# Last pass of a fused transformer layer: a convolution tap moved to ScalarE and GpSimd, and a ring of eight PSUM banks

**Profiler page.** How to read it: one execution, slowest core, us unless ns; L and a number is a source line. 1 busy time by engine, 2 the same in 40 slices (tenths; PEclk the granted TensorE clock), 3 DMA queues, 4 the chain that set the end, 5 groups by cost and what they waited for, 6 DMA issues and landing times.

```text
span 2404.5 us, 45573 instructions; the slowest of 8 cores (2380.0 to 2404.5 us)
## 1 busy us (share of the span) xinstructions
PE 2139.4 (89%) x14006; PEld 1050.6 (44%) x14006; DVE 1375.8 (57%) x2346; ACT 1402.3 (58%) x2318; POOL 605.6 (25%) x717
## 2 busy tenths in 40 slices
PE   4668878998799988999899998999999999998888
PEld 2434324443354434444454444544445444553333
DVE  3455674468736686367834588255772456712484
ACT  4345435465446656467674687746878468883451
POOL 2221472115501162013600045010450002400031
PEclk9889989999999999999999999999999999999999
DMA  8866988747685344634445444463434633334234
GB/s 169 166 172 165 174 179 172 199 118 200 143 220 166 119 141 130 190 96 155 131 136 179 121 140 117 136 191 113 133 112 129 186 110 107 104 108 143 80 129 132
DMA packets 133656, 349.31 MB, mean 145 GB/s; under 512 B 15440, under 2 KB 22352, under 8 KB 133008
## 3 DMA queue, kind: packets, MB, share of 16 engines
q1 hardware_dynamic: 120032, 305.07, 41.6%
q0 software_dynamic: 13392, 41.33, 11.2%
HBM read 337.20 MB, written 48.76 MB: 161 GB/s over the span
## 4 chain that ended last, share of the span: by engine, by line
PE 50%; DVE 14%; issue 12%; POOL 10%; DMA 7%; ACT 6%; SPq 1%; DVEq 0%; POOLq 0%; ACTq 0%
PE dd L731 16%; PE dd L1111 11%; PE dd L1046 6%; POOL SCR L712 5%; PE dd L874 4%; DMA kept_d<-WR 4%; DVE SCR L1621 4%; PE dd L1067 3%; DVE SCR L1624 3%; PE dd L926 3%; DVE HT L1443 2%; ACT PT L1344 1%; POOL SCR L709 1%; POOL SCR L656 1%; POOL XS L676 1%
## 5 line engine op out<-in xcount | busy, mean ns | idle before, releaser
L731 PE MATMUL dd<-HT,WR 128*128 128x512 bf16 (+1 forms) x3648 | 859.3, 384 | 90.6 <-DVE SCR L1624 77.4
L731 PEld LDWEIGHTS dd<-HT,WR 128*128 128x128 bf16 x3648 | 342.9, 99 | 515.9 <-issue 170.1
L1344 ACT ACTIVATE PT<-dd 128x1024 bf16<-128x1024 f32 (+2 forms) x387 | 365.7, 959 | 140.5 <-PE dd L1046 83.4
L1111 PE MATMUL dd<-SCR,WR 128*128 128x512 bf16 x1408 | 341.8, 382 | 6.0 <-DVE SCR L1624 4.0
L1358 ACT ACTIVATE SCR<-dd,VEC 128x512 f32<-128x512 f32 x352 | 272.0, 774 | 66.9 <-PE dd L731 63.0
L1621 DVE SCALAR_TENSOR_TENSOR SCR<-dd,VEC,SCR 128x511 f32<-128x511 f32 x352 | 261.6, 743 | 81.6 <-ACT ZZ L1359 79.9
L1046 PE MATMUL dd<-QTA,KR 80*128 80x512 bf16 x896 | 270.1, 383 | 18.7 <-ACT SCR L1344 7.4
L1624 DVE SCALAR_TENSOR_TENSOR SCR<-dd,VEC,SCR 128x510 f32<-128x510 f32 x352 | 263.5, 749 | 38.2 <-DVE SCR L1621 1.8
L1180 ACT ACTIVATE SCR<-XT 128x512 bf16<-128x512 f32 x128 | 80.6, 630 | 284.6 <-DVE XT L1450 274.4
L607 POOL TENSOR_TENSOR SCR<-SCR 128x512 f32<-128x512 f32 x64 | 83.6, 1306 | 645.8 <-DVE SCR L1464 645.7
L1329 ACT ACTIVATE SCR<-SCR 128x512 f32<-128x512 f32 x176 | 111.4, 633 | 212.5 <-POOL SCR L709 211.5
(11 more groups left out here) (139 smaller groups left out, 2555.8 us busy)
## 6 DMA issues: line engine op xcount, KB each, us to landing
WR<-kept_d SPq DMA_DIRECT2D x241, 512.0 KB, 4.2
WR<-kept_d SPq DMA_DIRECT2D x104, 352.0 KB, 3.4
XS<-xT SPq DMA_DIRECT2D x112, 256.0 KB, 4.4
WR<-kept_d SPq DMA_DIRECT2D x84, 256.0 KB, 3.4
kept_d<-WR SPq DMA_DIRECT2D x36, 512.0 KB, 7.6
WR<-w_up POOLq DMA_DIRECT2D x33, 512.0 KB, 8.8
XT<-xT SPq DMA_DIRECT2D x64, 256.0 KB, 4.8
yT<-OST SPq DMA_DIRECT2D x64, 256.0 KB, 4.5
```

The costliest lines, as they stand in the source:

```text
L731: mm = pe.matmul(PSB[bank][:, 0:cols], wt[:, k, cc * 128:(cc + 1) * 128], src[:, k, 0:cols], start=(k == 0), stop=(k == KC - 1))
L1111: mm = pe.matmul(PSB[bank], wt[:, k % 11, :], ACTT[:, k, :], start=(k == 0), stop=(k == NC - 1))
L1344: act.activation(PT3[m % 3][:, 0:end], DD[m % 2][:, 0:end], AF.Exp, scale=0.125).then_inc(a_pt, 1)
```

**Old kernel.**

| | us |
|---|---|
| median of 3 runs | 2404.36 (2399.55 to 2407.43) |
| the profiled execution, span of its slowest core (core 3) | 2404.5 |
| spans of the 8 cores | 2380.0 to 2404.5 |
| PE busy | 2139.4 (89%) |
| ACT busy | 1402.3 (58%) |
| DVE busy | 1375.8 (57%) |
| POOL busy | 605.6 (25%) |
| last pass: first up-projection matmul of gate 0 starts | 2267.34 |
| last pass: carry additions (L709) follow each other every | 4.09 |
| last pass: last product (L1662) starts | 2367.08 |

**Computes.**

```python
D_MODEL, SEQ, BATCH, D_FF, CONV_WIDTH = 1024, 4096, 8, 2816, 3

def _conv_ffn(h, w_up, conv_w, conv_b, w_down):
    up = h @ w_up                      # 1024 -> 5632, the gate half and the value half
    C = up.shape[-1]
    rhs = conv_w.reshape(CONV_WIDTH, 1, C).astype(up.dtype)
    up = lax.conv_general_dilated(up, rhs, window_strides=(1,), padding=[(CONV_WIDTH - 1, 0)],
                                  dimension_numbers=('NWC', 'WIO', 'NWC'),
                                  feature_group_count=C) + conv_b
    gate, val = up[..., :D_FF], up[..., D_FF:]
    return (jax.nn.silu(gate) * val) @ w_down

# in reference(): x = x + _conv_ffn(_rms_norm(x, norm_ffn_g), w_up, conv_w, conv_b, w_down)
```

**Modification.** Three things, all in the last stretch alone. Value half: ScalarE makes a second product from PSUM, the chunk times its second tap, into a scratch tile (`TAP`, in space of the finished queries), GpSimd adds that to the value tile, shifted by one column, between its carry addition and its multiplication, and VectorE adds only the remaining tap. The ring has eight PSUM banks in place of three, in the order 5, 6, 7, 0, 1, 2, 3, 4; from the fourth entry on these banks must be free of the cross-attention's output. ScalarE's copies of the last two columns (`ZZ`) are left out, as no tile follows.

```diff
--- before.py
+++ after.py
@@ -206,6 +206,11 @@
     return units, entries, order
 
 
+def ring_banks(i):
+
+    return (5, 6, 7) if i + 1 < NT else (5, 6, 7, 0, 1, 2, 3, 4)
+
+
 def first_norms(t):
 
     return 8 * t + 8 if t < 2 else 15 + t
@@ -318,6 +323,8 @@
     COS, SIN = f32(9408, 512), f32(9920, 512)
     SQM = bf(10432, 1024).rearrange("p (s t) -> p s t", s=2)
     SQA = bf(10944, 1024).rearrange("p (s t) -> p s t", s=2)
+
+    TAP = [QTA[:, 2 * j:2 * j + 2, :].rearrange("p h t -> p (h t)").bitcast(F32) for j in range(3)]
 
     IDENT = CB[:, C_ID:C_ID + 128]
     ONES = CB[:, C_ONES:C_ONES + 128]
@@ -709,6 +716,9 @@
                     pool.tensor_tensor(GAVL[:, m % 3, :, 0:2], GAVL[:, m % 3, :, 0:2], ZC[:].rearrange(
                         "p (v g) t -> p g v t", v=2)[:, m], op=ALU.add).then_inc(g_carry, 1)
                     pool.wait_ge(g_carry, NC * i + m + 1)
+                    if a == NT:
+                        own(pool.tensor_tensor(VL[m % 3][:, 1:T], TAP[m % 3][:, 0:T - 1], VL[m % 3][:, 1:T], op=ALU.add))
+                        own_wait()
                     pool.tensor_tensor(VL[m % 3], GA[m % 3], VL[m % 3], op=ALU.mult).then_inc(g_mul, 1)
                 elif what == "sum":
                     sums(i, *m)
@@ -1076,9 +1086,13 @@
                 elif what == "mm":
                     e, k0, k1 = m
                     kind, g = entries[e]
-                    bank = 5 + e % 3
+                    ring = ring_banks(i)
+                    bank = ring[e % len(ring)]
                     if k0 == 0:
-                        pe.wait_ge(v_empty, e0 + max(e - 2, 0))
+                        pe.wait_ge(v_empty, e0 + max(e + 1 - len(ring), 0))
+                        if a == NT and e == 3:
+                            pe.wait_ge(v_xadd, 16 * (i + 1))
+                            pe.wait_ge(a_rn, 4 * i + 3)
                     if kind == "u":
                         if k0 == 0:
                             weights("u", a, g)
@@ -1345,18 +1359,26 @@
                 elif what == "empty" and entries[m][0] == "sqs":
                     act.wait_ge(pe_s1, first_norms(a + 1))
                     act.wait_ge(v_ht1, 8 * (a + 1))
-                    inverse_root(R_1[:], PSB[5 + m % 3], float(D), a_rn1, 2 * (a + 1))
+                    inverse_root(R_1[:], PSB[ring_banks(i)[m % 3]], float(D), a_rn1, 2 * (a + 1))
                 elif what == "empty" and entries[m][0] in ("gate", "val"):
                     kind, c = entries[m]
                     val = 1 if kind == "val" else 0
                     ch = 22 * val + c
-                    pp = PSB[5 + m % 3]
+                    ring = ring_banks(i)
+                    pp = PSB[ring[m % len(ring)]]
                     dst = (VL if val else GA)[c % 3]
                     act.wait_ge(pe_up, 44 * i + 2 * c + val + 1)
                     if c >= 3:
                         act.wait_ge(v_act, NC * i + c - 2)
-                    act.activation(dst, pp, AF.Identity, bias=vcol(V_CB + ch), scale=vcol(V_CW + ch * 3 + 2))
-                    act.activation(ZZ[:, ch, :], pp[:, T - 2:T], AF.Copy).then_inc(a_conv, 1)
+                    if a < NT:
+                        act.activation(dst, pp, AF.Identity, bias=vcol(V_CB + ch), scale=vcol(V_CW + ch * 3 + 2))
+                        act.activation(ZZ[:, ch, :], pp[:, T - 2:T], AF.Copy).then_inc(a_conv, 1)
+                    elif val:
+                        act.activation(dst, pp, AF.Identity, bias=vcol(V_CB + ch), scale=vcol(V_CW + ch * 3 + 2))
+                        act.activation(TAP[c % 3], pp, AF.Copy, scale=vcol(V_CW + ch * 3 + 1)).then_inc(a_conv, 1)
+                    else:
+                        act.activation(dst, pp, AF.Identity, bias=vcol(V_CB + ch),
+                                       scale=vcol(V_CW + ch * 3 + 2)).then_inc(a_conv, 1)
                     if not val and c:
                         tanh(i, c - 1)
                 elif what == "act" and m == NC - 1:
@@ -1594,7 +1616,8 @@
 
             def emptied(e):
                 kind, g = entries[e]
-                pp = PSB[5 + e % 3]
+                ring = ring_banks(i)
+                pp = PSB[ring[e % len(ring)]]
                 if kind == "sqs":
                     first_norm(a + 1, 0)
                 elif kind == "u":
@@ -1618,6 +1641,10 @@
                     ch = 22 * val + g
                     A = (VL if val else GA)[g % 3]
                     dve.wait_ge(a_conv, 44 * i + 2 * g + val + 1)
+                    if val and a == NT:
+                        dve.scalar_tensor_tensor(A[:, 2:T], pp[:, 0:T - 2], vcol(V_CW + ch * 3), A[:, 2:T], op0=ALU.mult,
+                                                 op1=ALU.add).then_inc(v_empty, 1)
+                        return
                     own(dve.scalar_tensor_tensor(A[:, 1:T], pp[:, 0:T - 1], vcol(V_CW + ch * 3 + 1), A[:, 1:T], op0=ALU.mult,
                                                  op1=ALU.add))
                     own_wait()
```

**After the run.** The kernel needs nearly the same time, 0.43% more.

The changed kernel took 2414.82 us (median), the kernel before, in the same rounds, 2405.67 us. The ratio is 1.0043, with a 95% interval of 1.0029 to 1.0056: slower by about 10 us, or 0.4%. The profiled execution took 2412.3 us, with a span of 2411.3 us on its slowest core, core 1. The ratios here leave disturbed runs out, which the medians in us do not, so the two can differ slightly.

The account below looks back on a forecast made before the run. The prediction took a loop through VectorE and GpSimd, not TensorE, to bound the last pass's up-projection: 2404.4 + 12.5 (22 longer pairs) + 1.5 (slower down-projection start) = 2418.4 us; predicted 2418 us, range 2411 to 2425.

Parts of the forecast that it names:

- the loop through VectorE and GpSimd: Up-projection of the last pass: VectorE taps, GpSimd carry and multiplication, VectorE product set the pace; 4.09 grows to 4.66 us a pair.
- GpSimd's addition: Last up-projection, ahead of the multiplication: adds 1.28 us plus 0.15 us wait; with -0.85 us for the tap, 22 pairs give +12.5 us.
- VectorE's load as the limit: Last up-projection: 0.85 us less on VectorE leaves TensorE's 3.61 us a pair, about 2394 us in all; faster given 0.04.
- The ring of eight banks: Last up-projection: the eight PSUM banks let TensorE run ahead, which doesn't shorten the loop.
- ScalarE's third read: Last up-projection: three PSUM reads of 774 ns and a tanh of 633 ns, 2.96 us a pair, stay hidden.
- copies left out: Last up-projection: ScalarE's omitted copies are not in the loop, so no time was counted for them.
- the slower start of the down-projection: After the last product: TensorE idles most of four periods before it, so a lower granted clock adds 1.5 us.

**Why the prediction was right, and which terms were off.**

The kernel got slower by 10.4 us in the cut from the last pass's first up-projection matmul to the end, ratio 1.0043 (1.0029 to 1.0056); the forecast was +14 us (2418 us, where 2414.8 was measured).

**The main cause was named: the loop through VectorE and GpSimd.** VectorE runs its program in order, and in that order the product of pair g-1 stands ahead of the taps of value half g. So the tap of one value half, GpSimd's work on it, the product and the next tap form a closed loop, whose sum is the length of a pair as long as no other engine needs longer. The change took a tap of VectorE, 0.85 us, out of it and put GpSimd's addition, 1.24 us with its wait, in; the other steps came out 0.03 us shorter, and the sum of the steps went from 4.09 to 4.45 us. The pairs went from 4.10 to 4.45 us on average, and the last product came 7.56 us later (+0.25 for the first pair, 21 times 0.35 for the others). Two runs show that it is the loop. With VectorE's product moved behind the next tap, and not one operation more or less, the pair fell to 3.54 us and the 147.55 us from first matmul to end to 128.55. With the addition left out (and with it one tap of the convolution) and the order kept it fell to 3.42 to 3.47 us, where TensorE is busy without a break.

**The rival, VectorE's load as the limit (about 2394 us), did not come.** (Its sum took 3.61 us a pair for TensorE; without a break TensorE needs 3.45 us, as the run without the addition shows, which would have made it about 2390 us.) VectorE did lose an operation of 0.74 us per pair, and waited 1.57 us in place of 0.37 us for each multiplication. Work taken from an engine that closes a loop helps by what it takes from the loop, and here the helper's share was larger than what was taken.

**The ring of eight banks was said not to shorten the loop: right.** With the ring of eight banks alone, and VectorE's taps as before, the pair stayed at 4.10 us, although TensorE waited for VectorE 3 times in 65 us where it had done so 17 times in 70. The Trainium skill, Perfetto Trace Analysis, section Optimization Strategy, says that the same gap repeating on the engine that should be saturated can mean that PSUM or SBUF is too small for the next tile. The gap of 0.47 us in every pair looked like that, but more banks did away with the gap and not with the time: it was the trace of a loop elsewhere.

**ScalarE's third read: hidden, as said; copies left out: not tested alone.** ScalarE's third read of PSUM stayed in the run without the addition, which reached TensorE's own pace. It is hidden only in this order: with the product moved behind the next tap, its 0.67 us are one of the steps that add up to 3.54 us. No run leaves out the copies of the last two columns alone; the steps of the loop account for the pair without them.

**Term mis-sized: GpSimd's addition.** The forecast put 1.28 us in for it, the duration of the multiplication, and 0.15 us for the wait, so a loop of 4.66 us and +12.5 us for 22 pairs (less 0.85 us these two are 0.58 us, and not the 0.57 us that it multiplied). The addition takes 1.09 us, 1.24 us from its start to the multiplication's, the loop 4.45 us, and the up-projection grew by 7.56 us. The trace of the kernel before had rows on both sides: GpSimd's running sums of the pooling, float32 additions of two shifted views with 521 to 527 columns, took 1.08 to 1.11 us each on average, but another float32 addition, of two tiles of 512 columns (the rotary embedding's), had the multiplication's median of 1.27 us, and a multiplication of a tile of 512 columns by itself took 1.04 us. So the duration isn't set by the operation alone, and which of these rows the new addition would follow could not be told from them. The Trainium skill, GPSIMD Engine Reference, section Elementwise — side-by-side cycle accounting, gives about 2.6 cycles an element for a two-input operation; at its clock of 1.2 GHz that is an estimate of 1.11 us for 512 columns. The new addition agrees with it (1.09 us for 511 columns), the multiplication of this kernel doesn't (1.27 us). The Trainium skill, Perfetto Trace Analysis, section GPSIMD Engine Instruction, advises to time GpSimd from start to start; that spacing, 1.24 us, is what enters the loop.

**Term mis-sized, and its reason only half right: the slower start of the down-projection.** The forecast was 1.5 us, from TensorE idling most of four periods after it had run ahead; it idled 4.07, 3.86 and 3.86 us in the last three, and 2.83 us was measured. The first 8 us of the down-projection ran at a granted clock of 0.64 (part of the time at the 1.2 GHz level: matmuls begun 0.43 us apart in place of 0.21), where the kernel before ran them at 1.00. But with the ring put back to three banks, so that TensorE could not run ahead, six of eight cores still took 40.15 to 40.57 us from the last product to the end, in place of 37.5. There TensorE had 3.25 us of idleness ahead of the last product, against 1.74 us in the kernel before, and 0.84 us in each pair against 0.47: on these cores the longer loop was enough. The ring alone, without the longer loop, cost 1.49 us. How early the clock fell made no difference to the tail, only how long it stayed low behind the tail's first matmul (0.84 us after the start of the last product). In the changed kernel it fell 10.5 us before that start and with three banks, on those six cores, 0.2 to 0.4 us before, but in both it rose again about 6.6 us after it, and the tails are alike; with the ring alone it rose after 3.9 us. Half of the time from the tail's first matmul to the rise gives, as an estimate, 2.9 and 1.5 us, and 2.83 and 1.49 us were measured. The two terms missed in opposite directions, 4.9 us too much on the pairs and 1.3 us too little on the tail, so the total came nearer (3.6 us under the forecast) than its larger term; that part of the hit is luck.

**Open:** why, with three banks and the same idleness, two of eight cores came out faster than the other six (37.42 and 38.67 us), and what makes GpSimd's multiplication 0.18 us longer than its new addition. The kernel before with its product moved behind the next tap, and the tap left on VectorE, was not run.

**What to carry to other kernels.**

Before work is moved from a loaded engine to an idle one, write down which operations wait for each other in a circle, the program order of in-order engines included, and add up their start-to-start times: a pair costs that sum, and a busy share of 26% on the helper is no argument. If the sum grows, the kernel gets slower even where every engine has room, and moving one instruction in the program order can open the circle (here 19.0 us less than the changed kernel, and 8.6 us less than the kernel before). A repeated wait for a buffer can be a symptom of such a circle, and a deeper ring then changes only where the waiting shows.

**What the runs showed of the hardware that was not expected.**

- With the product moved behind the next tap, GpSimd's carry addition of 4 columns took 0.51 us in every pair, where it takes 0.20 us in the changed kernel. It began 0.22 us after VectorE's product (0.68 us, both inputs in SBUF) and ended 0.05 us after it; the product wasn't longer. The Trainium skill, SBUF — State Buffer, section Who interferes with whom, says that a VectorE instruction with two SBUF inputs and a GpSimd instruction that reads SBUF exclude each other, and that the second one waits until the first is through. These rows agree. From the carry's start to ScalarE's tanh, a step of the new loop, it was 0.67 us in place of 0.35 in the changed kernel; without that the loop's 3.54 us would be, as an estimate, 3.22 us, and TensorE's own 3.45 us would be the limit. In the kernel before, in the last pass, the product always waited for GpSimd, so the two never met.
- With three banks and the longer loop, TensorE's idleness (3.25 us before the last product and 0.84 us in each pair, against 1.74 and 0.47 before) went with up to 3 us of later time through the granted clock: 2.7 us or more on six cores, 1.2 us on one and nothing on one of the same execution. With the product moved, 2.07 to 3.12 us of idleness before the last product went with 1.3 to 1.7 us on all eight.
- ScalarE's product from PSUM with a scale and no bias (the copy function) took 0.68 us for 128 by 512, the one with scale and bias 0.76 to 0.78 us.
